# The last four rows of V summed by VectorE instead of TensorE, and the order of tile 0's compressed columns

**Profiler page.** How to read it: one execution, slowest core, us unless ns; L and a number is a source line. 1 busy time by engine, 2 the same in 40 slices (tenths; PEclk the granted TensorE clock), 3 DMA queues, 4 the chain that set the end, 5 groups by cost and what they waited for, 6 DMA issues and landing times.

```text
span 1150.2 us, 11259 instructions
## 1 busy us (share of the span) xinstructions
PE 1005.6 (87%) x3319; PEld 542.6 (47%) x3319; DVE 636.5 (55%) x1479; ACT 271.9 (24%) x743; POOL 533.0 (46%) x589
## 2 busy tenths in 40 slices
PE   3999989999998687787977878778789999999998
PEld 3868665855544232332323333233235645575454
DVE  6527676796765764765776756754442044211522
ACT  3012232122131220111123111110102273215340
POOL 1301000667777777777777777777760012000100
PEclk9999999989999999899998889989899999999999
DMA  9997574999999999999999999999999533234300
GB/s 343 328 357 280 205 257 181 327 355 410 408 410 409 413 413 411 412 414 413 410 413 413 411 412 413 413 411 413 414 410 342 189 146 95 81 119 147 147 1 36
DMA packets 121617, 361.75 MB, mean 315 GB/s; under 512 B 13432, under 2 KB 16128, under 8 KB 121440
## 3 DMA queue, kind: packets, MB, share of 16 engines
q0 software_dynamic: 76000, 276.39, 61.0%
q1 hardware_dynamic: 42928, 82.97, 20.2%
q10 hardware_dynamic: 2640, 1.81, 0.5%
HBM read 360.08 MB, written 1.05 MB: 314 GB/s over the span
## 4 chain that ended last, share of the span: by engine, by line
PE 51%; DMA 23%; POOL 11%; issue 6%; DVE 6%; ACT 2%; POOLq 0%; SPq 0%; DVEq 0%; ACTq 0%
PE bank L1522 14%; PE bank L1478 13%; DMA wring<-in_peer_u,ids 10%; PE bank L1245 8%; DMA R<-in_peer_u,ids 6%; POOL wring L761 6%; PE bank L1226 2%; DMA wring<-in_peer_v,ids 2%; PE bank L1291 2%; PE bank L1235 2%; POOL R L761 2%; DMA last_row<-in_peer_v,ids 2%; DMA modb<-in_peer_u,ids 1%; DMA wring<-in_ada_w 1%; POOL modb L761 1%
## 5 line engine op out<-in xcount | busy, mean ns | idle before, releaser
L1478 PE MATMUL bank<-wring,R 128*128 128x512 f32 x512 | 250.1, 644 | 51.7 <-ACT R L987 43.3
L2024 DVE CUSTOM_DVE_ANT_0 wring<-wring,bank 128x1024 f32<-128x1024 f32 x160 | 195.1, 1219 | 141.1 <-DMA wring<-in_peer_u,ids 140.5
L1478 PEld LDWEIGHTS bank<-wring,R 128*128 128x128 f32 x512 | 102.2, 206 | 197.1 <-issue 143.8
L761 POOL DMA_INDIRECT wring<-in_peer_v,ids x160 | 152.0, 950 | 55.5 <-issue 40.6
L761 POOL DMA_INDIRECT wring<-in_peer_u,ids x160 | 152.1, 951 | 52.1 <-issue 36.9
L1522 PE MATMUL bank<-wring,hT 128*128 128x512 f32 (+1 forms) x384 | 167.4, 588 | 3.0 <-ACT R L1176 2.5
L800 POOL TENSOR_SCALAR small<-small 128x2 f32<-128x2 f32 (+3 forms) x16 | 3.1, 193 | 315.9 <-ACTq L857 171.9
L1478 PE MATMUL bank<-R,modb 128*128 128x512 f32 x192 | 104.3, 705 | 40.8 <-ACT modb L987 40.7
L1522 PEld LDWEIGHTS bank<-wring,hT 128*128 128x128 f32 x384 | 71.1, 190 | 83.8 <-issue 79.6
L1478 PEld LDWEIGHTS bank<-R,modb 128*128 128x128 f32 x192 | 42.7, 229 | 102.4 <-issue 55.3
L2024 DVE CUSTOM_DVE_ANT_0 modb<-modb,bank 128x1024 f32<-128x1024 f32 x48 | 58.6, 1221 | 44.8 <-DMA modb<-in_peer_u,ids 44.8
(11 more groups left out here) (285 smaller groups left out, 1276.1 us busy)
## 6 DMA issues: line engine op xcount, KB each, us to landing
wring<-in_w_in SPq DMA_DIRECT2D x14, 2048.0 KB, 9.5
wring<-in_ada_w SPq DMA_DIRECT2D x8, 2048.0 KB, 13.4
wring<-in_w_out SPq DMA_DIRECT2D x6, 2048.0 KB, 10.3
wring<-in_ada_w SPq DMA_DIRECT2D x8, 1024.0 KB, 14.8
wring<-in_peer_wq SPq DMA_DIRECT2D x2, 2048.0 KB, 8.6
wring<-in_w_in SPq DMA_DIRECT2D x2, 1792.0 KB, 13.1
wring<-in_peer_u,ids POOLq DMA_INDIRECT x160, 11.0
wring<-in_peer_v,ids POOLq DMA_INDIRECT x160, 11.3
```

The lines of the kernel that those rows point to most:

```text
L761: pool.indirect_dma_start(dst, None, table, bass.IndirectOffsetOnAxis(index, 0)).then_inc(landed, 16)
L1478: last = pe.matmul(pb[half][:, :], diag[b][:, s, :], v_place(n, b, s)[:, half * 512:(half + 1) * 512], start=False, stop=closing and s == ...
L2024: dve.tensor_tensor_reduce(row, row, h_psum(t), 1.0, 0.0, ALU.mult, ALU.add, a8[:, b, s:s + 1]).then_inc(u_free, 1)
```

**Timings so far.**

| | before |
|---|---|
| median of 3 runs | 1153.5 us (1152.59 to 1154.21) |
| the profiled execution, its time | 1152.2 us |
| its span | 1150.2 us |
| mean granted TensorE clock | 0.958 |
| TensorE busy | 1005.6 us (87%) |
| VectorE busy | 636.5 us (55%) |
| ScalarE busy | 271.9 us (24%) |
| GpSimd busy | 533.0 us (46%) |

**Computes.**

```python
def peer(h, wq, subkeys, u_tab, v_tab):
    ...                                   # ids, gates: 8 heads x 16 experts of each token
    def block(args):
        xb, ib, gb = args
        ub = jnp.take(u_tab, ib, axis=0)
        a = jnp.einsum('td,ted->te', xb, ub, preferred_element_type=jnp.float32)
        w = gb * jax.nn.gelu(a, approximate=False)
        vb = jnp.take(v_tab, ib, axis=0)
        return jnp.einsum('te,ted->td', w.astype(vb.dtype), vb)
...
        x = x + g2 * peer(h2, peer_wq[l], peer_subkeys[l], peer_u[l], peer_v[l])
    return rmsnorm(x, final_g)
...
    for l in range(DEPTH_2):
        h = rmsnorm_2(x, norm_g[l])
        z = h @ w_in[l]
        (g_q, g_k, g_v, g_lr, g_gate,
         c_q, c_kv, k_pe, m_gate) = jnp.split(z, split_idx, axis=-1)
        ...
        x = x + jnp.concatenate([o_gla, o_mla], axis=-1) @ w_out[l]
```

**Patch.** VectorE weights and sums the last four rows of V of tile 1 in the place of the first of them, adds both PSUM banks to the sum, gates it and adds it to x. TensorE's closing group has four rows instead of eight, and ScalarE makes four diagonals for it. The load of the layer's fourth chunk of weights, whose place those rows hold, waits for x. In the first layer alone, all of tile 0's compressed columns come ahead of tile 1's transposes.

```diff
--- before.py
+++ after.py
@@ -45,6 +45,7 @@
 GROUP = 8
 NG = NT * SLOTS // GROUP
 DEEP = 8
+CLOSING = 4
 PIECES = NT * PH // 2
 GPP = NG // PIECES
 
@@ -694,6 +695,8 @@
             for n in range(4):
                 if n == 2:
                     await_full(sp, ("peer", NT - 1, 1))
+                if n == 3:
+                    sp.wait_ge(x_ready, NT + 3)
                 layer_chunk(n, 0)
             with sp.Fori(0, LAYERS - 1) as l:
                 for n in range(4, CPL):
@@ -979,9 +982,9 @@
                 act.wait_ge(u_free, (n + 1) * GROUP)
                 act.activation(g8[:, b, :], a8[:, b, :], ACT.Gelu).then_inc(gelu_ready, 1)
 
-            def diagonals(n, b, first=False):
+            def diagonals(n, b, first=False, rows=GROUP):
                 act.wait_ge(weights_ready, n + 1)
-                for s in range(GROUP):
+                for s in range(rows):
                     if not first:
                         act.wait_ge(v_free, (n - 2) * GROUP + s + 1)
                     act.activation(diag[b][:, s, :], ident, ACT.Copy, scale=w8[:, b, s:s + 1]).then_inc(diag_ready, 1)
@@ -1035,7 +1038,7 @@
                 for b in range(GPP):
                     if not (first and b == 0):
                         gelu(k * GPP + b, b % 2)
-                        diagonals(k * GPP + b, b % 2, first and b < 2)
+                        diagonals(k * GPP + b, b % 2, first and b < 2, CLOSING if last and b == GPP - 1 else GROUP)
                     if early is not None and 0 < GPP * early + b <= len(late_router()):
                         for job in late_router()[GPP * early + b - 1]:
                             evac_router(job)
@@ -1471,15 +1474,15 @@
 
             def peer_group(n, b, t, pair=None, closing=False):
                 pb = [bank[banks.jobs[("peer", t, half)][0]] for half in range(2)]
-                for s in range(GROUP):
+                for s in range(CLOSING if closing else GROUP):
                     rows_landed(pe, v_landed, n, b, s, pair)
                     pe.wait_ge(diag_ready, n * GROUP + s + 1)
                     for half in range(2):
                         last = pe.matmul(pb[half][:, :], diag[b][:, s, :], v_place(n, b, s)[:, half * 512:(half + 1) * 512],
-                                         start=False, stop=closing and s == GROUP - 1, skip_group_check=True)
-                        if closing and s == GROUP - 1:
+                                         start=False, stop=closing and s == CLOSING - 1, skip_group_check=True)
+                        if closing and s == CLOSING - 1:
                             full(last, ("peer", t, half))
-                    if not (closing and s == GROUP - 1):
+                    if not (closing and s == CLOSING - 1):
                         last.then_inc(v_free, 1)
 
             pe.wait_ge(ids_ready, 1)
@@ -1527,9 +1530,11 @@
                 gqk = [("gqk", j) for j in range(2)]
                 tile_products("zT", gqk, w512(0), 0, l)
                 w = w512(1)
-                rows_part(("c", 0), w, LR + CW, 0, 0, 4)
+                before = 4 if l > 0 else KD
+                rows_part(("c", 0), w, LR + CW, 0, 0, before)
                 transpose_tile("zT", 1, l * (2 * NT) + 4 * NT, l)
-                rows_part(("c", 0), w, LR + CW, 0, 4, KD)
+                if before < KD:
+                    rows_part(("c", 0), w, LR + CW, 0, before, KD)
                 tile_products("zT", gqk, w512(0), 1, l)
                 rows_part(("c", 1), w, LR + CW, 1, 0, KD)
                 w_v = w512(2)
@@ -2122,8 +2127,28 @@
                 chain.end_loop(half - 2)
             piece(PIECES - 1, NT - 1, False)
             release_rows(1)
-            for part in range(2):
-                add_experts(1, part)
+
+            def last_experts():
+
+                n, t = NG - 1, NT - 1
+                total = v_place(n, 1, CLOSING)
+                dve.wait_ge(weights_ready, NG)
+                for s in range(CLOSING, GROUP):
+                    rows_landed(dve, v_landed, n, 1, s)
+                    if s == CLOSING:
+                        chain.link(dve.tensor_scalar(total, total, w8[:, 1, s:s + 1], None, ALU.mult))
+                    else:
+                        chain.link(dve.scalar_tensor_tensor(total, v_place(n, 1, s), w8[:, 1, s:s + 1], total, ALU.mult, ALU.add))
+                for part in range(2):
+                    await_full(dve, ("peer", t, part))
+                b0 = banks.jobs[("peer", t, 0)][0]
+                chain.link(dve.tensor_tensor(total, psum[:, b0:b0 + 2, :].rearrange("p a b -> p (a b)"), total, ALU.add))
+                for part in range(2):
+                    dve.sem_inc(bank_free[banks.jobs[("peer", t, part)][0]], 1)
+                chain.link(dve.tensor_tensor(total, total, modb[:, 5, :], ALU.mult))
+                dve.tensor_tensor(xrow[:, t, :], xrow[:, t, :], total, ALU.add).then_inc(x_ready, 1)
+
+            last_experts()
             final_norm(1)
             chain.link(dve.memset(aT.rearrange("p a b c -> p (a b c)"), 0.0))
```

**After the run.** New time over old: 1.0019, so close to no change.

The kernel with the change took 1155.7 us (1154.17 to 1157.3, 21 runs) against 1153.45 us before in the same series: ratio 1.0019, 95% interval 1.0012 to 1.0026, that is 1.4 to 3.0 us slower.

What follows compares the result with a forecast made beforehand. TensorE was taken to set the pace where the change acts. Terms of -0.5 (earlier start), +1.7 (low clock) and +0.7 us (uncovered copies) sum to +1.9 us, carried to the end: 1155.4 us, range 1153.2 to 1157.8.

Steps and rivals of the forecast that it cites:

- tile 0's products start: Behind TensorE's closing group: 6.9 us freed become a 6.2 us wait, so TensorE starts at about 882.9, 0.5 us earlier.
- they run at low clock: Tile 0's products behind the new wait: half of 3.4 us charged for a low granted clock, 1.7 us lost.
- transposes of tile 1 and the copies of them that nothing covers: Before tile 1's products: no matmuls cover the copies of the transposes to hT, about 0.7 us more.
- The freed time becomes a wait: TensorE behind the closing group: half of 13.73 us leaves, the load's release does not move, 6.2 us of wait follow.
- When the load lands: First block of w_in: load leaves at 873.23; weight load at 882.86 names it as last awaited; TensorE starts about 882.9.
- VectorE's own rows: VectorE's seven operations of some 1.2 us each end with x about 3 us earlier; TensorE isn't waiting, so no gain.
- The way in which it might have been faster: First block lands as TensorE finishes, nearly 6 us of 6.9 stay: 1147.5 us; chance of faster by over 0.2%: 0.06.

**Why the prediction was right, and where a term was off.**

**The outcome.** The change made the kernel 2.25 us slower (1153.45 to 1155.7 us, ratio 1.0019, interval 1.0012 to 1.0026). The main cause: TensorE can't use the time that VectorE frees, as its next products need the first block of the layer's weights, whose load is released at the same point as before and takes 9.1 us. TensorE stood idle for 5.8 of the 6.9 us, and behind the idle time it was granted 0.51 of full clock for 3 us. That low clock turned a change worth nothing into a loss: with twelve filler matmul instructions put into the wait and nothing else altered, the kernel took 1153.27 us against 1153.24 us before (ratio 0.9999, 0.9990 to 1.0008). And that it is the block's landing which stands in the way is shown by a kernel that loads only one eighth of it, and so doesn't compute the result: 1149.11 us against 1153.35 us (ratio 0.9963, 0.9948 to 0.9977). In the times the two halves of the change add up: the four rows alone cost 1.5 us (1154.74 against 1153.24), the new order of the columns alone 0.6 us (1153.87 against 1153.24), though each has an interval of some 1 us to either side.

The prediction had 1155.4 us, 1.9 us more than before, made of four steps. Each is set beside the profile. Starts are counted from the start of TensorE's closing group, its last sums of rows of V:

| step | forecast | profile before to after |
|---|---|---|
| tile 0's products start | -0.5 us | 13.74 to 12.65 us: -1.1 |
| they run at low clock | +1.7 | 7.14 to 8.80 us: +1.7 |
| transposes of tile 1 and the copies of them that nothing covers | +0.7 | 0.87 to 1.70 us: +0.8 |
| tile 1's products | none | 7.14 to 7.38 us: +0.2 |
| sum | +1.9 | +1.6; timed +2.25 (1.4 to 3.0) |

The forecast of the time came within 0.3 us, and part of that is luck. The terms for the start and for tile 1's products were off in opposite directions, by 0.6 and 0.2 us, and the low clock, charged at one size, had another in another kernel.

**The freed time becomes a wait: right.** The prediction said that half of 13.73 us leaves TensorE, that the load's release does not move, and that 6.2 us of idle time take its place. The closing group took 7.0 us, the load left 3.5 us after its start in both kernels, and the wait was 5.8 us.

**When the load lands: the term that was mis-sized.** The prediction took the start at 882.9 us, on the scale of the trace before, from the weight load that names the transfer as the last thing it waited for. That weight load stood behind the last matmuls and only bounds the landing. Of the load that was issued at 873.23, the trace before says:

```profile
wring<-in_w_in SPq DMA_DIRECT2D x1, 2048.0 KB, 9.4
```

So it was there at 882.6 us, and with the change it took 9.1 us. The step was worth 1.1 us and not 0.5.

**The low clock: right in kind, and its size varies.** The prediction charged 1.7 us from a place in the trace before where an idle time of 3.6 us was followed by 3.4 us at 0.53. The profile of the change shows 1.7 us. With the four rows moved and the old order kept, the stretch at half clock lasted twice as long and cost 3.1 us (10.20 us for products that take 7.14). Two further kernels with waits of 5.4 and 6.0 us, one with the next block held back and one with the load released earlier, had 8.93 and 9.04 us. With the wait filled, 2.3 us came back in the times. A single forecast of 1.7 us was the low end. Not all of it is the clock: behind a wait of about 1 us that left the clock at full, the same products took 7.41 us, so some 0.3 us come with the wait itself and 1.4 to 2.8 us with the clock. The Trainium skill (TensorE: Matmul & The Clock Gate, Part 1) says of the start of a kernel that the number of matmuls that run at the low clock differs between runs of one kernel. Here, behind a wait inside a kernel, single executions of different kernels differ too, from 1.7 to 3.1 us.

**The order of the columns: right.** With the change all of tile 0's compressed columns come ahead of tile 1's transposes. The prediction charged 0.7 us because no matmuls then cover ScalarE's copies of the transposed rows to the place (`hT`) that the next products read. With the order alone changed, 0.83 us appear between the transposes and tile 1's products, and the kernel took 1153.87 us against 1153.24 us (ratio 1.0003, 0.9993 to 1.0012), too little for the times to tell from none. In the whole change the step is the same, 1.70 us instead of 0.87. The 0.2 us by which tile 1's products themselves ran longer was not foreseen; it comes along with the new order, and so with the wait of 0.83 us that now stands ahead of them: 7.38 us with the order changed alone, 7.14 us with the four rows moved alone. It is of the size of the 0.3 us that tile 0's products took longer behind a short wait at full clock.

**VectorE's own rows: right.** The prediction had x, the sum that VectorE completes, 3 us earlier and without value; it came 3.4 us earlier, and no wait of TensorE names it. With only one eighth of the block loaded, where TensorE waited 1.05 us instead of 5.8, no wait of TensorE named it either.

**The way in which it might have been faster: no.** The prediction named a block that lands as TensorE finishes, 1147.5 us. Neither the free queues nor an earlier release bring that. With the load released by the last row of U, and no longer by the second row of the closing group, it left 6.4 us earlier and landed 0.2 us later, counted from the closing group's first matmul, and the kernel took 1155.93 us against 1153.24 us (ratio 1.0020, 1.0010 to 1.0029). With the second block held back until the first had landed, the first took 8.75 us, hardly less. Only fewer bytes came near it, at 1149.1 us, in the kernel that leaves the rest of the block out.

**What stays open.** The profile of the change starts its closing group 2.65 us later than the profile before. Profiles of six other kernels, much the same up to there, spread over 2.5 us, and the one with the four rows moved and the old order kept starts its closing group 0.1 us earlier than before. So the shift is taken for a difference of executions, which isn't shown. The times can't tell whether the loss is 1.6 us, as the profile shows from the closing group to the end of tile 1's products, or 2.3 us; a low clock that often lasts longer than in the one profile would explain the rest, but no run shows how often it does. Why the earlier release made the rows of V and the block late together wasn't settled.

**What to carry to other kernels.**

Before work is moved off the engine that sets the pace, look at what its next instructions wait for, when that was released and when it lands (the view of the DMA issues has the time to landing): a load that lands just behind the work is hidden by it, and stands in the open once the work is gone. Charge the clock as well: here idle times of 5.4 to 6.0 us cost another 1.7 to 3.1 us behind them, and filler matmuls gave back 2.3 us. A load issued earlier gained nothing here while the queues were still busy with what the engines need first; count its bytes and those ahead of it.

**What the runs showed of the hardware.**

- A wait of just under 6 us was followed by one stretch of 3 us at half clock in the profile of the change (8.80 us for tile 0's products) and by two with the four rows moved alone (10.20 us); waits of 0.94 and 1.05 us, behind the filler matmuls and the short block, left the clock at full, and the products behind them took 7.41 us, against 7.14 us behind no wait.
- A load of 2048 KB landed 8.75 us after its issue when nothing followed it, 9.1 to 9.4 us with the next block behind it, and 15.8 us when issued while the last gathers were still running. One of 256 KB took 4.36 us, with the next block behind it. Between the two lies a rate of 390 to 420 GB/s, and, as an estimate from these numbers, some 3.7 us that do not depend on the bytes (4.36 us less 0.26 MB at that rate). The trace of the load with nothing behind it shows most of them: 1.3 us after the issue with the queues at 61 GB/s, and 1.75 us ahead of the landing with the queues at 40 GB/s.
- The Trainium skill (DMA: Bandwidth & Descriptors, Anatomy of one DMA) has about 2.0 us of fixed cost and 436 GB/s for loads that GpSimd issues. The loads here are issued by SyncE: the rate is near, the fixed part larger (3.7 us); the measurement decides for this case.
